# FFN weight pieces loaded with the way back's chunks, and the projection ahead of keys times values

**Profile.** One profiled execution on the slowest core, in us unless ns is written; L12 is line 12 of the kernel. 1 busy time (PEld: TensorE's weight loads), 2 busy tenths in 40 slices (PEclk: granted clock), 3 DMA queues, 4 the chain that ended last, 5 costly groups with the idle time before them and its releaser, 6 DMA issues.

```text
span 1342.9 us, 26783 instructions; the slowest of 8 cores (1321.7 to 1342.9 us)
## 1 busy us (share of the span) xinstructions
PE 1130.1 (84%) x9376; PEld 821.9 (61%) x9376; DVE 636.4 (47%) x1241; ACT 577.0 (43%) x1147; POOL 426.4 (32%) x434
## 2 busy tenths in 40 slices
PE   0369888899987798888657777799999999999996
PEld 0248777788654455454344555486776868678683
DVE  3447778887443444445466655532222323222231
ACT  2367666676554464655435555321221212112120
POOL 2516766776432210000124434121231312123102
PEclk9979999999998899899759989899999999999998
DMA  9965784542799655611786875321020201101000
GB/s 284 238 220 174 207 232 158 176 155 80 128 143 140 133 118 97 155 56 57 211 287 185 296 249 171 118 107 32 32 64 1 64 6 58 48 17 63 1 33 32
DMA packets 47266, 168.78 MB, mean 126 GB/s; under 512 B 5280, under 2 KB 13088, under 8 KB 44192
## 3 DMA queue, kind: packets, MB, share of 16 engines
q1 hardware_dynamic: 40656, 126.81, 28.8%
q0 software_dynamic: 4752, 24.53, 12.8%
q10 hardware_dynamic: 1728, 15.73, 3.6%
HBM read 162.06 MB, written 46.82 MB: 156 GB/s over the span
## 4 chain that ended last, share of the span: by engine, by line
PE 60%; DVE 10%; issue 9%; DMA 9%; ACT 8%; POOL 4%; SPq 1%; DVEq 0%; ACTq 0%; POOLq 0%
PE psum L931 23%; PE psum L953 11%; PE psum L628 6%; DMA x<-xp 3%; PE psum L881 3%; PE psum L716 2%; PE psum L608 2%; PE psum L703 2%; DVE cv L1379 2%; PE psum L611 2%; DMA qT_s<-qT_own 2%; DMA m_t<-m 2%; POOL xs L1788 2%; PE psum L749 1%; PE psum L747 1%
## 5 line engine op out<-in xcount | busy, mean ns | idle before, releaser
L931 PE MATMUL psum<-hfT,Wfi 128*128 128x256 bf16 x2816 | 312.8, 273 | 3.1 <-DVE hfT L1692 3.1
L931 PEld LDWEIGHTS psum<-hfT,Wfi 128*128 128x128 bf16 x2816 | 275.8, 98 | 37.6 <-issue 3.8
L1728 DVE TENSOR_TENSOR gu<-psum,sg 128x256 bf16<-128x256 f32 x176 | 73.2, 423 | 210.8 <-ACT sg L1291 210.0
L1291 ACT ACTIVATE sg<-psum 128x256 f32<-128x256 f32 x176 | 65.9, 383 | 232.2 <-PE psum L931 229.4
L1788 POOL TENSOR_SCALAR xs<-x,st 128x1024 f16<-128x1024 f32 x55 | 159.3, 2897 | 9.8 <-POOL st L1782 9.8
L953 PE MATMUL psum<-Wfo,gu 128*128 128x512 bf16 x704 | 153.3, 379 | 0.0
L628 PE MATMUL psum<-hT,Wk 128*128 128x258 bf16 x1024 | 130.8, 284 | 8.3 <-DVE cv L1382 5.9
L953 PEld LDWEIGHTS psum<-Wfo,gu 128*128 128x128 bf16 x704 | 68.9, 98 | 81.3
L628 PEld LDWEIGHTS psum<-hT,Wk 128*128 128x128 bf16 x1024 | 101.2, 101 | 25.0 <-issue 9.1
L594 PE MATMUL psum<-ident_h,xs 128*128 128x128 f16 x512 | 42.5, 232 | 67.9 <-POOL xs L1788 51.5
L1939 POOL TENSOR_TENSOR xb<-tt,xb 128x1024 f32<-128x1024 f32 x12 | 28.1, 2346 | 224.8 <-DVE tt L1751 224.8
(11 more groups left out here) (245 smaller groups left out, 1873.4 us busy)
## 6 DMA issues: line engine op xcount, KB each, us to landing
x<-xp SPq DMA_DIRECT2D x67, 512.0 KB, 5.0
wm<-w_mod SPq DMA_DIRECT2D x32, 512.0 KB, 4.3
wfi_s<-w_fi POOLq DMA_DIRECT2D x16, 704.0 KB, 17.7
Wfi<-wfi_s ACTq DMA_DIRECT2D x8, 1408.0 KB, 9.8
xb<-xp SPq DMA_DIRECT2D x16, 512.0 KB, 4.9
out<-oo SPq DMA_DIRECT2D x16, 512.0 KB, 3.0
x_s<-xb SPq DMA_DIRECT2D x13, 512.0 KB, 3.9
Wfo<-wfo_s SPq DMA_DIRECT2D x2, 2816.0 KB, 18.0
```

Source lines behind the costliest of these rows:

```text
L931: ins = pe.matmul(banks[m % 4][:, half * 256:(half + 1) * 256], lhsT=Wfi[kc][:, c0:c0 + 128], rhs=hfT_ring[gi % 2][:, kc, :], start=(kc == ...
L1291: act.activation(out=sg_ring[m % 3], in_=banks[m % 4][:, 0:256], func=AF.Silu).then_inc(s_sg, 1)
L1728: dve.tensor_tensor(out=gu[f], in0=banks[m % 4][:, 256:512], in1=sg_ring[m % 3], op=ALU.mult).then_inc(s_gu, 1)
```

**Old kernel.**

| | before |
|---|---|
| median of 3 runs | 1345.6 us |
| the profiled execution's own time | 1344.46 us |
| span of its slowest core | 1342.9 us |
| spans of all cores | 1321.7 to 1342.9 us |
| TensorE busy | 1130.1 us (84%) |
| VectorE busy | 636.4 us (47%) |
| ScalarE busy | 577.0 us (43%) |
| GpSimd busy | 426.4 us (32%) |

**Computes.**

```python
h_fwd = mlstm_chunkwise(qm, km, vm, i_f, f_f)
h_bwd = flip(mlstm_chunkwise(flip(qm), flip(km), flip(vm), flip(i_b), flip(f_b)))
h_m = rms_norm(h_fwd + h_bwd, g_mlstm_out.reshape(N_HEADS_M, HEAD_DIM_M))
h_m = (jax.nn.sigmoid(o_m) * h_m.reshape(b, s, M_W)).astype(x.dtype)
mix = jnp.concatenate([att, h_m], axis=-1) @ w_out
x = x + gate1 * mix
hff = rms_norm(x, g_norm2) * (1.0 + scale2) + shift2
gte, up = jnp.split(hff @ w_ffn_in, 2, axis=-1)
ff = (jax.nn.silu(gte) * up) @ w_ffn_out
return x + gate2 * ff
```

**Modification.** In the list of the way back, E comes ahead of the scaling hs of the chunk two places on, and the projection op comes directly behind hT, ahead of kvb, where it was last. The two Wfi pieces that were issued behind the last convolution of the first phase are now issued with chunks; the eight pieces go with chunks 0, 1, 2, 3, 4, 6, 8 and 10 of the way back, where six went with chunks 0, 1, 3, 5, 7 and 9.

```diff
     for n in range(NT - 1, -3, -1):
+        if n >= 0:
+            L.append(("E", n))
         if n + 2 < NT:
             L.append(("hs", n + 2))
         if n >= 0:
-            L += [("E", n), ("bq", n)]
+            L.append(("bq", n))
         if 0 <= n + 1 < NT:
             L += [("Rf", n + 1), ("Rb", n + 1)]
         if n >= 0:
             L.append(("S", n))
         if n + 2 < NT:
-            L.append(("hT", n + 2))
+            L += [("hT", n + 2), ("op", n + 2)]
         if n >= 0:
             L.append(("kvb", n))
         if n == -1:
             L.append(("fs", 1))
         if 0 <= n + 1 < NT:
             L += [("sq", n + 1), ("rs", n + 1)]
-        if n + 2 < NT:
-            L.append(("op", n + 2))
...
                 if key == ("q", 15, 3):
                     finish(79)
                     act.wait_ge(d_wfi, 16 * 24)
-                    load_wfi(0)
-                    load_wfi(1)
...
-                if k in (0, 1, 3, 5, 7, 9):
-                    load_wfi(2 + (0, 1, 3, 5, 7, 9).index(k))
+                if k in (0, 1, 2, 3, 4, 6, 8, 10):
+                    load_wfi((0, 1, 2, 3, 4, 6, 8, 10).index(k))
```

**Outcome.** Change in run time: -0.59%.

The changed kernel takes 1339.94 us (median of 20 runs, lowest 1335.6), the kernel before 1348.95 us beside it (median of 20). The ratio is 0.9941, with a 95% interval of 0.9927 to 0.9954: 8.0 us less (0.0059 x 1348.95), between 6.2 and 9.8. The medians take in all runs and the ratio only the fast ones (in a slow run the cores of one die have a lower granted clock and the time is longer), so the two medians differ by a little more. The profiled execution took 1338.54 us, and its slowest core spans 1337.0 us.

The account below looks back on a forecast made before the run. The prediction took a once-a-chunk chain of waits, with no engine full, to bound the way back. It subtracted 13.5 us for the new order and 4 us for the moved pieces from 1345.6 us: 1328 us, range 1313 to 1341 us.

Parts of the forecast that it names:

- E ahead of the scaling, and the projection in a bank that waits for no hf, save 13.5 us in thirteen chunks: Way back: two overlapping savings, scaling 1.04 us and hf wait 1.53 us; only the smaller counted, 13 x 1.04 = 13.5 us.
- the scaling leaves the chain: Way back: with E ahead of hs, Em needs only its matmuls and no longer follows the 1.04 us scaling hm.
- 10.2 us a chunk: Way back before the change: period from the first hf at 706.16 us to 838.75 us, thirteen chunks later.
- Two pieces fewer ahead of the way back save 4 us: Ahead of the way back: two 1408 KB pieces worth 9.8 us of transfer; 4 us counted, as part of the chain is arithmetic.
- The share of 94%: Ahead of the way back: DMA engines 94% busy at 287 GB/s in the stretch that the two pieces leave.
- The FFN passes the saving on: FFN after the way back: filled by TensorE, so both savings come off the total, 1345.6 - 13.5 - 4 = 1328 us.
- The strongest way to slower: Way back: new circle some 10.5 us a chunk; with early pieces eating the 4 us, 1350 us; slower given 0.08.

**Why the prediction had the direction right and the size too large.**

The change made the kernel faster by 0.59% (0.9927 to 0.9954), and the cause is the new order of steps in the way back. With the order alone the kernel took 0.9911 of the time before (0.9881 to 0.9941); with the new times of the weight pieces alone it took 0.9997 (0.9981 to 1.0014). The forecast was 17.6 us; the gain was 8.0 us. Below, an interval is the time from one chunk's hf (VectorE's reading of the chunk's numerators) to the next one's, of which a core has 15; sums of intervals are the mean of eight cores in one execution.

**E ahead of the scaling, and the projection in a bank that waits for no hf, save 13.5 us in thirteen chunks.** The two moves bring the gain, but not in this way, and the agreement of one sum with 13.5 us is luck. The step that failed here is that the scaling leaves the chain and that 1.04 us a chunk go with it: a chunk that no transfer disturbs went from 9.5 to 9.0 us, 0.5 us less. The projection got the bank of bq, another gate step, and in chunks that no transfer disturbed it waited some 0.8 us for ScalarE's reading of it (qe). On ScalarE qe stands behind the scaling. So in the changed kernel a chunk's chain runs from the projection over E and its exponential Em to the scaling (1.27 us), over qe (1.01 us), and back to the projection.

The other part of the gain the prediction did not have. Its 10.2 us a chunk were a mean of two kinds, some 9.5 us and some 11 us, the long ones with a projection such as that of 5.30 us instead of 3.61, at a granted clock of 0.62; 31 of the 32 intervals over 10.8 us (of 104) held one of more than 4.5 us. Moving the projection alone left one interval over 10.8 us, and a mean of 9.7 us: 133.6 us for the 14 intervals behind the first instead of 139.0, and 0.9944 of the time. Moving E alone left the short chunks at 9.5 us and 23 long ones: 137.2 us, 0.9963. Only the two together give 9.0 us, because at 9.5 us two chains had closed at once: hf, squares, root, scaling, Em; and hf, projection, E, Em. Shortening one leaves the other.

With both moves, and with nearly all of the pieces' bytes taken out of the way back, the 14 intervals took 125.3 us, 13.7 us less. Some 6.5 us of that are 0.5 us in each of thirteen chunks. The rest is the long chunks, and waits for transfers that the kernel before had as well (1.9 us a core for one load). The old order was not run without those bytes, so the share of the order alone in the 13.7 us is not shown.

**Two pieces fewer ahead of the way back save 4 us.** This term failed; it measured nothing: the new times of the pieces alone gave the ratio 0.9997. In the stretch from 660 to 680 us the DMA share fell from 0.94 to 0.46 between the profiled cores, but TensorE was busy for 9.01 us of 20 instead of 9.23, at the same granted clock of 0.59. The way back began at a mean of 687.3 us, against 684.2 before. Even with the pieces cut to 64 KB each it began at 686.0 us. The share of 94% told that the transfers were many, not that the chain waited for those.

**The FFN passes the saving on, so it may be summed.** That held for what reached it, but the sum left out the transfers as a bound of the way back itself. This is the step that failed and cost the most. The faster chunks ask for the same bytes in less time, and the pieces of 1408 KB travel beside them. On the profiled core the 129 KB of a chunk's forward state took 14.6 us to land at worst; with the pieces cut to 64 KB, 8.0 us at worst on that kernel's slowest core. TensorE waited 7.6 us a core for that state (mean of eight cores), against 1.9 before the change and none with the pieces cut. The two moved pieces are not the main reason: with the new order and the old times of the pieces the wait was 6.9 us a core. In the changed kernel the 14 intervals took 133.1 us instead of the 125.3 with the pieces cut: 7.8 us of 13.7 given back. The bytes, more than their order in the queue, are the cause. With the 2 MB of queries, keys and values that four chunks share issued behind the single chunk's loads, the wait moved one and two chunks on, stayed at 7.2 us a core, and the time was 0.9918 (0.9888 to 0.9947), not told apart from the changed kernel's. At a second point the same bytes cost time before the change too: the first interval was 13.5 us before and 13.8 after, and 9.0 with the pieces cut.

The Trainium skill, in "DMA: Bandwidth & Descriptors", section "Issuing engines are not separate DMA queues", says that transfers started by different engines "will ultimately run on the same 16 DMA engines and interleave with each other". The traces agree: pieces issued by ScalarE delayed the loads issued by SyncE, 14.6 us at worst against 8.0 with those pieces cut to 64 KB.

**The strongest way to slower was a new circle through scaling, transposition, projection, E and Em at 10.5 us a chunk, with the pieces eating the 4 us: 1350 us.** Both came true in part. A circle of this kind bounds the chunk now, with qe in place of the transposition, but at 9.0 us: the prediction had put 5.30 us into the projection, and it took 3.61 us where no transfer had stopped TensorE. What was lost to transfers in the way back was 7.8 us.

Two things stay open besides. The way back, from the first hf to the last, became 5.6 us shorter in the traces, the time 8.0 us (6.2 to 9.8). A profile is one execution: the mean span of the eight cores fell by only 3.4 us between the two profiled (1333.6 to 1330.2), so these two do not show where the rest lies. And whether the moved pieces cost something beside the new order (0.9941 with them, 0.9911 without) is not settled: the two 95% intervals overlap.

**What to carry to other kernels.**

When a chain's period is shortened, work out the bytes that each period needs at the new pace before the saving is summed: here the intervals lost 13.7 us with most of the weights' bytes taken out and 5.9 us with them, because 11 MB of weights and the chunks' own loads shared the same stretch. When a step is moved out of a chain, look where it comes back: the scaling left the way to Em and stood in the way to qe, for which the projection now waited. Look at single periods before taking their mean: a period of 10.2 us was really 9.5 and 11 us, with two chains of equal length and a clock that fell in some of the periods, so each move alone brought part, and both together more. A full DMA window says nothing by itself: ask which instruction waits for one of its transfers.

**What the runs showed of the hardware.**

The granted clock of TensorE fell without any long pause. In the kernel before, the profiled core's longest wait between 712 and 840 us was 1.8 us, yet projections with a wait of 1.53 us ahead of them ran now at a granted clock of 0.62 (5.30 us), now at 1.00 (3.61 us). Read in windows of 1 us, it was 0.50 from 778 to 781 us, in the first of the two, and 1.00 from 782 us on: 0.62 is a mixture of two levels. The Trainium skill, in "TensorE: Matmul & The Clock Gate", Part 1, gives the two levels as 1.2 and 2.4 GHz, and the traces agree in that one is half the other. With the wait for hf taken away, 7 of 104 projections took over 4.5 us, where 31 had before.

A small load can take as long as a large one that it shares the engines with: on one core of the changed kernel 129 KB landed in 2.8 us at best and in 14.6 us at worst, within 150 us, where the median piece of 1408 KB took 10.3 us.
